# A two-layer hybrid trunk: high-low products 256 wide in one accumulator, each result read from PSUM once

## The diff under test

The three products all become 256 wide and go to the same 256 columns; both output tiles share one PSUM bank. ScalarE reads a finished half directly into its destination, with the SiLU or tanh where there is one; in the output projection VectorE reads it with the residual add.

```diff
                     for j in tiles:
-                        acc = ps[:, 2 * half + j, :]
+                        acc = ps[:, half, T * j:T * j + T]
...
+                        w_hi, w_lo = w2[:, s, kk, 0, :], w2[:, s, kk, 1, :]
+                        h_hi, h_lo = hb[:, k0 + k, 0, :], hb[:, k0 + k, 1, :]
+                        t = slice(P * j, P * j + P)
                         if tokens:
...
+                            products = ((h_hi[:, t], w_hi), (h_hi[:, t], w_lo), (h_lo[:, t], w_hi))
                         else:
...
-                        if k > 0:
-                            mm(acc[:, T:], a_lo, m_hi, start=False, stop=False, skip_group_check=True)
-                        last = mm(acc, a_hi, m_both, start=(k == 0), stop=(k == nk - 1), skip_group_check=True)
-                        if k == 0:
-                            last = mm(acc[:, T:], a_lo, m_hi, start=False, stop=False, skip_group_check=True)
+                            products = ((w_hi[:, t], h_hi), (w_hi[:, t], h_lo), (w_lo[:, t], h_hi))
+                        for i, (held, moved) in enumerate(products):
+                            last = mm(acc, held, moved, start=(k == 0 and j == 0 and i == 0),
+                                      stop=(k == nk - 1 and i == 2), skip_group_check=True)
...
-            def evac(h0, half, n_done, tiles=2):
+            def evac(half, n_done, dst, tiles=2):
                 act.wait_ge(chunk_done, n_done + W2)
-                act.wait_ge(acc_read, h0 + 2)
-                A(half_lo[:, 0:tiles, :], ps[:, 2 * half:2 * half + tiles, 0:T], ACT.Copy).then_inc(lo_copied, 1)
+                A(dst, ps[:, half, 0:T * tiles].rearrange("p (a t) -> p a t", t=T), ACT.Copy).then_inc(acc_read, 1)
...
                     def first_gates():
-                        evac(h0, 0, n0 + CH_HALF)
-
-                    def first_silu():
-                        act.wait_ge(acc_read, h0 + 3)
-                        A(gate[:, 0, :, :], gate[:, 0, :, :], ACT.Silu).then_inc(silu_ready, 1)
+                        act.wait_ge(chunk_done, n0 + (CH_HALF + W2))
+                        A(gate[:, 0, :, :], ps[:, 0, :].rearrange("p (a t) -> p a t", t=T),
+                          ACT.Silu).then_inc(acc_read, 1)
+                        act.wait_ge(acc_read, h_l + H_GATE + (g * 2 + 3))
+                        act.sem_inc(silu_ready, 1)
...
-                    evac(h0 + 1, 1, n0 + CH_PAIR)
-                    act.wait_ge(acc_read, h0 + 4)
-                    A(gate[:, 1, 0, :], gate[:, 1, 0, :], ACT.Silu).then_inc(silu_ready, 1)
-                    own.do(A(gs5[:, g, :], gate[:, 1, 1, :], ACT.Silu))
+                    act.wait_ge(chunk_done, n0 + (CH_PAIR + W2))
+                    A(gate[:, 1, 0, :], ps[:, 1, 0:T], ACT.Silu).then_inc(silu_ready, 1)
+                    A(gs5[:, g, :], ps[:, 1, T:], ACT.Silu).then_inc(acc_read, 1)
...
-            def evac(h0, half, dst, tiles=2):
-                dve.wait_ge(lo_copied, h0 + 1)
-                V.tensor_tensor(dst, half_lo[:, 0:tiles, :], ps[:, 2 * half:2 * half + tiles, T:],
-                                ALU.add).then_inc(acc_read, 1)
...
                 def out_end(i, h):
-                    z = zb[:, bass.ds(i * 4 + 2 * h, 2), :]
-                    evac(h_l + H_OUT + (i * 2 + h), h, z)
-                    dve.wait_ge(acc_read, h_l + H_OUT + (i * 2 + (h + 3)))
+                    dve.wait_ge(chunk_done, n_l + N_OUT + (i * CH_PAIR + (CH_HALF * (h + 1) + W2)))
                     dve.wait_ge(xold_loaded[h], l * 128 + (i * 16 + 16))
-                    V.tensor_tensor(z, z, gate[:, h, :, :], ALU.add).then_inc(outx, 1)
+                    V.tensor_tensor(zb[:, bass.ds(i * 4 + 2 * h, 2), :], gate[:, h, :, :],
+                                    ps[:, h, :].rearrange("p (a t) -> p a t", t=T), ALU.add).then_inc(outx, 1)
```

More of the change, by code:

```diff
@@ L38 @@
 H_GLU = H_GATE + 2 * G8
-H_OUT = H_GLU + 4
-H_LAYER = H_OUT + 16
+H_LAYER = H_GLU + 4
 Y_GLU = {3: 0, 5: 1, 6: 2, 7: 3, 9: 4, 10: 5, 13: 6, 14: 7}
@@ L84, in trunk @@
         gs5 = sb("gs5", [P, G8, T])
-        half_lo = sb("half_lo", [P, 2, T])
         gate = sb("gate", [P, 2, 2, T])
@@ L153, in trunk @@
         xold_loaded, x_stored, out_stored = [sem("xold_loaded0"), sem("xold_loaded1")], sem("x_stored"), sem("out_stored")
-        hi_ready, w2_ready, chunk_done = sem("hi_ready"), sem("w2_ready"), sem("chunk_done")
-        lo_copied, acc_read = sem("lo_copied"), sem("acc_read")
+        hi_ready, w2_ready, chunk_done, acc_read = sem("hi_ready"), sem("w2_ready"), sem("chunk_done"), sem("acc_read")
         squares_made, sx_ready, x_ready = sem("squares_made"), sem("sx_ready"), sem("x_ready")
@@ L273, in chunk @@
                     for j in tiles:
-                        acc = ps[:, 2 * half + j, :]
+                        acc = ps[:, half, T * j:T * j + T]
                         s = c % W2
+                        w_hi, w_lo = w2[:, s, kk, 0, :], w2[:, s, kk, 1, :]
+                        h_hi, h_lo = hb[:, k0 + k, 0, :], hb[:, k0 + k, 1, :]
+                        t = slice(P * j, P * j + P)
                         if tokens:
-                            a_hi, a_lo = hb[:, k0 + k, 0, P * j:P * j + P], hb[:, k0 + k, 1, P * j:P * j + P]
-                            m_both, m_hi = w2[:, s, kk, :, :].rearrange("p a c -> p (a c)"), w2[:, s, kk, 0, :]
-                        else:
-                            a_hi, a_lo = w2[:, s, kk, 0, P * j:P * j + P], w2[:, s, kk, 1, P * j:P * j + P]
-                            m_both, m_hi = hb[:, k0 + k, :, :].rearrange("p a c -> p (a c)"), hb[:, k0 + k, 0, :]
-                        if k > 0:
-                            mm(acc[:, T:], a_lo, m_hi, start=False, stop=False, skip_group_check=True)
-                        last = mm(acc, a_hi, m_both, start=(k == 0), stop=(k == nk - 1), skip_group_check=True)
-                        if k == 0:
-                            last = mm(acc[:, T:], a_lo, m_hi, start=False, stop=False, skip_group_check=True)
+                            products = ((h_hi[:, t], w_hi), (h_hi[:, t], w_lo), (h_lo[:, t], w_hi))
+                        else:
+                            products = ((w_hi[:, t], h_hi), (w_hi[:, t], h_lo), (w_lo[:, t], h_hi))
+                        for i, (held, moved) in enumerate(products):
+                            last = mm(acc, held, moved, start=(k == 0 and j == 0 and i == 0),
+                                      stop=(k == nk - 1 and i == 2), skip_group_check=True)
                 last.then_inc(chunk_done, 1)
@@ L499, in _ @@
                     if c % CH_HALF == 0:
-                        pe.wait_ge(acc_read, h_l + (H_OUT + c // CH_HALF + 1))
+                        pe.wait_ge(acc_read, h_l + (H_GLU + c // CH_HALF + 5))
                     if c == 6:
@@ L509, in _ @@
                 with pe.Fori(1, 8) as i:
-                    n0, h0 = n_l + N_OUT + i * CH_PAIR, h_l + H_OUT + i * 2
+                    n0, x0 = n_l + N_OUT + i * CH_PAIR, l * 16 + i * 2
                     for c in range(CH_PAIR):
                         if c % CH_HALF == 0:
-                            pe.wait_ge(acc_read, h0 + (c // CH_HALF + 1))
+                            pe.wait_ge(outx, x0 + (c // CH_HALF - 1))
                         chunk(n0, c, c // CH_HALF)
@@ L586, in _ @@
                         split_hi(c + 2, l * 32 + (c + 3))
+                    if c == CH_HALF - 1:
+                        act.wait_ge(x_stored, 16 * (16 * l + 1))
                     if c % CH_HALF == CH_HALF - 1:
-                        evac(h_l + c // CH_HALF, c // CH_HALF, n_l + (c + 1))
+                        h = c // CH_HALF
+                        evac(h, n_l + (c + 1), zb[:, 2 * h:2 * h + 2, :])
                 with act.Fori(1, 8) as i:
-                    n0, h0 = n_l + i * CH_PAIR, h_l + i * 2
+                    n0 = n_l + i * CH_PAIR
                     for c in range(CH_PAIR):
@@ L593, in _ @@
                         if c % CH_HALF == CH_HALF - 1:
-                            evac(h0 + c // CH_HALF, c // CH_HALF, n0 + (c + 1))
+                            h = c // CH_HALF
+                            evac(h, n0 + (c + 1), zb[:, bass.ds(i * 4 + 2 * h, 2), :])
                 for c in range(CH_PAIR):
                     hi(n_l + 8 * CH_PAIR, c)
-                    if c % CH_HALF == CH_HALF - 1:
-                        evac(h_l + (16 + c // CH_HALF), c // CH_HALF, n_l + (8 * CH_PAIR + c + 1), 2 - c // CH_HALF)
+                    if c == CH_HALF - 1:
+                        evac(0, n_l + (8 * CH_PAIR + c + 1), zb[:, KT:KT + 2, :])
+                    if c == CH_PAIR - 1:
+                        evac(1, n_l + (8 * CH_PAIR + c + 1), kg[:, :].unsqueeze(1), 1)
                 for c in range(2 * CH_PAIR):
@@ L601, in _ @@
                     if c % CH_HALF == CH_HALF - 1:
-                        evac(h_l + (H_V + c // CH_HALF), (c // CH_HALF) % 2, n_l + (N_V + c + 1))
+                        h = c // CH_HALF
```

(49 more changed lines are left out.)

## The computation

```python
for l in range(2):                       # D_MODEL 4096, 256 tokens, float32
    z = rms_norm(x, norm_g[l]) @ w_in[l]
    (s5_u, s5_gate, mla_cq, mla_ckv, mla_kr, mla_gate, gla_q, gla_k, gla_v,
     gla_glr, gla_gate, lru_u, lru_gate) = split_cols(z)
    # each of the four mixers: y = rms_norm(mixer(...)) * silu(gate)
    # s5_mixer ends with y * sigmoid(y @ w_glu + b_glu)
    y = concatenate([y_s5, y_mla, y_gla, y_lru], axis=-1)
    x = x + y @ w_out[l]
return rms_norm(x, final_g)
```

## Baseline

| | before |
|---|---|
| measured time, median of 3 | 3036.13 us |
| profiled execution: span | 3025.8 us |
| TensorE (PE) busy | 2907.6 us (96%), 16280 matmuls, granted clock 0.990 of full |
| weight loads (PEld) busy | 2460.9 us (81%), 16280 |
| VectorE (DVE) busy | 2025.1 us (67%) |
| ScalarE (ACT) busy | 1590.9 us (53%) |
| GpSimd (POOL) busy | 780.8 us (26%) |
| ScalarE copy of a half (L539), 128x512 | 116, mean 586 ns |
| VectorE add of the gate halves (L873) | 40, median 675 ns |

### Its profile

How to read it: one execution, slowest core, us unless ns; L and a number is a source line. 1 busy time by engine, 2 the same in 40 slices (tenths; PEclk the granted TensorE clock), 3 DMA queues, 4 the chain that set the end, 5 groups by cost and what they waited for, 6 DMA issues and landing times.

```text
span 3025.8 us, 55799 instructions
## 1 busy us (share of the span) xinstructions
PE 2907.6 (96%) x16280; PEld 2460.9 (81%) x16280; DVE 2025.1 (67%) x3280; ACT 1590.9 (53%) x2834; POOL 780.8 (26%) x797
## 2 busy tenths in 40 slices
PE   6999999999999998999999999999999999899997
PEld 5888888787778777888878888787778787688886
DVE  7555567787777777565565555767778787755555
ACT  5444455555555565444454444555555555554443
POOL 3000021344444433111120000214444444321110
PEclk9999999999999999999999999999999999999998
DMA  6766676445555446777756666665444455467675
GB/s 229 229 188 187 187 200 182 136 140 147 139 141 146 140 114 187 208 213 210 206 147 187 187 187 188 191 180 138 140 138 139 138 146 141 119 197 209 207 217 178
DMA packets 273937, 522.29 MB, mean 173 GB/s; under 512 B 30641, under 2 KB 31425, under 8 KB 272833
## 3 DMA queue, kind: packets, MB, share of 16 engines
q1 hardware_dynamic: 257216, 477.13, 55.1%
q10 hardware_dynamic: 16640, 44.18, 4.5%
HBM read 508.60 MB, written 16.78 MB: 174 GB/s over the span
## 4 chain that ended last, share of the span: by engine, by line
PE 37%; DVE 5%; issue 3%; POOL 3%; ACT 2%; DVEq 0%; ACTq 0%; POOLq 0%
PE ps L284 21%; PE ps L283 11%; PE ps L394 1%; DVE w L867 1%; POOL sx L1441 1%; DVE g L1131 1%; POOL nf L1444 1%; ACT w L533 1%; DVE yy L1137 0%; PE ps L407 0%; PE ps L403 0%; POOL ssq L1409 0%; DVE zb L1374 0%; PE ps L286 0%; POOL sx L1408 0%
## 5 line engine op out<-in xcount | busy, mean ns | idle before, releaser
L284 PE MATMUL ps<-hb,w 128*128 128x512 f32 x6464 | 2281.8, 397 | 6.1 <-POOL hb L1404 6.1
L867 DVE TENSOR_TENSOR w<-raw,w 128x512 fp32r<-128x512 f32 x1760 | 1301.0, 743 | 863.0 <-ACT w L533 855.6
L283 PE MATMUL ps<-hb,w 128*128 128x256 f32 x6250 | 1787.0, 286 | 18.9 <-DVE w L867 13.6
L533 ACT ACTIVATE w<-raw 128x512 fp32r<-128x512 f32 x1760 | 1104.1, 630 | 1047.0 <-PE ps L284 1041.3
L284 PEld LDWEIGHTS ps<-hb,w 128*128 128x128 f32 x6464 | 1212.6, 189 | 279.6 <-issue 6.7
L283 PEld LDWEIGHTS ps<-hb,w 128*128 128x128 f32 x6250 | 1182.5, 189 | 79.5 <-issue 31.9
L1450 POOL TENSOR_TENSOR xx<-g,tab 128x512 f32<-128x512 f32 x64 | 95.5, 1492 | 368.9 <-DVE g L1131 366.9
L1420 POOL TENSOR_TENSOR ssq<-zb 128x256 f32<-128x256 f32 x4 | 3.9, 968 | 723.5 <-DVE zb L873 723.3
L1521 POOL TENSOR_TENSOR nf<-zb 128x256 f32 (+1 forms) x60 | 51.8, 863 | 533.6 <-DVE zb L1338 528.1
L284 PE MATMUL ps<-w,hb 128*128 128x512 f32 x512 | 179.2, 395 | 0.1
L1441 POOL TENSOR_SCALAR sx<-kc,pg 128x256 f32<-128x256 f32 x64 | 96.3, 1505 | 218.8 <-ACT tab L634 151.3
(11 more groups left out here) (287 smaller groups left out, 2391.6 us busy)
## 6 DMA issues: line engine op xcount, KB each, us to landing
raw<-in_w SPq DMA_DIRECT2D x1763, 256.0 KB, 2.8
mlaw<-in_mlaw ACTq DMA_DIRECT2D x16, 768.0 KB, 4.2
mlaw<-in_mlaw ACTq DMA_DIRECT2D x16, 512.0 KB, 4.5
gate<-xres ACTq DMA_DIRECT2D x32, 256.0 KB, 4.4
xres<-zb ACTq DMA_DIRECT2D x32, 256.0 KB, 3.7
mixw<-in_mixw ACTq DMA_DIRECT2D x16, 384.0 KB, 3.1
zb<-in_x SPq DMA_DIRECT2D x8, 512.0 KB, 7.1
xres<-in_x SPq DMA_DIRECT2D x4, 1024.0 KB, 6.0
```

Of the source, the lines that this page charges most:

```text
L283: mm(acc[:, T:], a_lo, m_hi, start=False, stop=False, skip_group_check=True)
L284: last = mm(acc, a_hi, m_both, start=(k == 0), stop=(k == nk - 1), skip_group_check=True)
L533: A(w2[:, d, :, 0, :], raw[:, s, :, :], ACT.Copy).then_inc(hi_ready, 1)
L867: V.tensor_tensor(w2[:, d, :, 1, :], raw[:, s, :, :], w2[:, d, :, 0, :].bitcast(F), ALU.subtract).then_inc(w2_ready, 1)
```

## Measured

Change in run time: +0.65%.

The change makes the kernel slower: 3053.9 us (median of 4 runs, 3053.14 to 3056.49) against 3034.9 us (median of 4 runs on the same chip, 3032.75 to 3036.74). The ratio is 1.0065, 95% interval 1.0051 to 1.008, or 19 us more. The profiled execution has a span of 3054.7 us, where before it was 3025.8.

What follows compares the result with a forecast made beforehand. TensorE was taken to bound the kernel, with the split costing about nothing. Gains of 10 us in the gate loop, 2.9 at layer ends and perhaps 1 elsewhere made 14: 3036 - 14 = 3022 us, range 3003 to 3038.

Steps and rivals of the forecast that it cites:

- TensorE bounds the kernel: Whole kernel: TensorE is busy 96% of the span, while ScalarE and VectorE spend much of theirs waiting for it.
- A 256-wide product costs half a 512-wide one: TensorE's stream: time goes by columns, 0.11 to 0.12 us against 0.24 us, so splitting the 512-wide product costs about nothing.
- In the input and output projections nothing moves: Input and output projections: VectorE and ScalarE keep ahead there, so no time was expected to change.
- The evidence for that step: Trace before: a 256-wide product followed by another with its own load starts it after 0.11 to 0.12 us.
- The strongest way to the other side: TensorE's queue, half as many instructions again: 4 ns on 12 products of 1760 chunks, 84 us, near 3106 us; slower 0.13.
- The gate loop gives 10 us back: Gate loop: about half of one VectorE add plus some hand-over comes back in 16 iterations, 16 x 0.6 = 10 us.
- The ends of the layers give 2.9 us: End of each layer: the copy and add ahead of the residual add leave the chain, 1.4 us each, together 2.9 us.
- The start of the GLU and the ends of the halves give 1 us: Start of the GLU and ends of the halves: perhaps 1 us more gained.

## Review

### Why the prediction was wrong

The prediction was 3022 us, 14 us faster; measured were 3053.9 against 3034.9 us, 19 us slower. The main cause is the third weight load and product for each output tile and contraction step. With the 512-wide product split alone, and nothing else changed, the kernel took 3080.77 us against 3034.15 us, 46.6 us more. With the new reads alone it took 3005.84 us, 28.3 us less. The two give 18.3 us, nearly the measured 19.

Below, a tile step is what the three products of one output tile and one contraction step take, by start times in the steady stream. Times of stages and pauses are read from the profiles, where the whole difference is 28.9 us and not 19, because the profiled execution of before was a quick one.

- *TensorE bounds the kernel.* Right: it was busy 96% of the span before and 97% after, and the input projection grew by 10.9 and 9.6 us in the profiles, about what its products cost more (1120 times 10.2 ns, 11.4 us).
- *A 256-wide product costs half a 512-wide one also where another weight load follows, since a load already hides behind 256 columns; so the split is free.* This is the step that failed. With the split a tile step became 360 ns instead of 349.8, and each of its products 120.0 ns. Before, one of two loads fell beside a 512-wide product of some 234 ns. In the new stream there is a load for every 120 ns, and loads of 128 columns came no closer than 113 ns on average where the moving columns were halved, or 111 to 112 ns where a product moved a single column. So a load is nearly as long as the 256-wide product beside it and has next to no room. With two of the three loads cut to 64 columns, the same number of instructions took 3013.51 us (one run); with 32 columns, 3015.25 us, and a tile step took 350 ns again, as before. So the length of the loads sets the loss, or the width of the products' output, which these edits narrowed too; it is not the number of instructions, and not the shared bank (separate banks: 3055.84 us). Why a product takes 120 ns, and neither the 113 of the loads nor the 116.7 with short loads, stays open.
- *In the input and output projections nothing moves.* This rests on the same step and failed with it: the two input projections grew by 10.9 and 9.6 us, the two output projections by 10.7 and 7.2 us.
- *The evidence for that step.* It was two consecutive 256-wide products between 512-wide ones, with times given to 0.01 us. A difference of 3.4 ns a product (360 - 349.8, over three) can't be seen in 0.11 and 0.12, yet it stands in 3 x 6976 products: 71 us, before what the gate loop absorbs. The count of instructions in a long stretch of before would have given the cost of a product to 1%, but of the old mixture only.
- *The strongest way to the other side: shorter distances can't be kept up, 4 ns on each product, 84 us.* The size was nearly right, 3.4 ns, and it happened. The reason given, more instructions in the queue, was not it: as many instructions with short loads took 347 to 353 ns a tile step. And its total was too high, because it left out that the gain is independent of it, and that the gate loop hides half: with the split alone the gate loops grew by 4.0 and 5.4 us where the products cost 10.4 more in each.
- *The gate loop gives 10 us back, since VectorE runs late there.* Right in kind and too small for the reads alone: with them the two loops were 16.4 us shorter. In the whole change, where the products cost more as well, they were 11.4 us shorter. With the reads alone, TensorE's wait for the S5 state in the first fell from 13.8 to 8.2 us. How the rest of the 8.0 us of that loop divides among the waits for weights and at the ends of iterations was not taken apart.
- *The ends of the layers give 2.9 us, 1.4 each.* Right for the end of the program: from the last low part on 1.9 us are gone, and the residual add starts 0.11 us behind the last product, where a 0.61 us copy and a 0.70 us add preceded it. Too much for the end of the first layer, where the pause in the large products went from 12.3 to 11.5 us.
- *The start of the GLU and the ends of the halves give 1 us.* Too little: at the start of the GLU alone the pause became 2.7 and 1.8 us shorter.

The Trainium skill, "TensorE: Matmul & The Clock Gate", section "Back-to-back issue gap", says that in a stream of weight loads and matmuls the spacing is set by both operations. That agrees: 120 ns with full loads, 115.6 to 117.8 with shorter ones. Its table of gaps there, for isolated matmuls, has 262 cycles for 256 columns, 109 ns at 2.4 GHz; no stream here reached that, 115.6 ns being the shortest mean, and the measurement decides. Its section "LDWEIGHTS (loading the stationary operand)" gives columns / 1.2 in ns, which would be 107 ns for 128; here the loads came 113 ns apart at full clock. The recorded lengths agree in the difference: in the run with short loads, 188 ns with 128 columns and 134 with 64, 54 ns less.

### What to carry to other kernels

Count weight loads as well as columns: three 256-wide products with three loads took 360 ns where a 256- and a 512-wide one with two loads cost 350, though the columns are the same. Where a load is about as long as the product beside it, cutting a wide product in two is no free exchange for a simpler read-out, and a small loss in each step outweighs what is won at the edges. Measure a change of instruction widths alone first. Here the two halves of the change could not be had apart: the reads alone were worth 28.3 us, but only with two of the three products left out of the result, since one read can take them all only when they stand in the same columns, and that is what the split, at 46.6 us, was for. And read a busy share of loads with care: it was 150.00 of 150 us both at 360 ns for the three products and, with shorter loads, at 353.

### What the hardware showed that was not expected

**TensorE stayed at its low clock through whole stages although it never waited in them.** In the run with half the moving columns (second and third product of each tile 128 wide, with full loads), the input projections took 718.2 us each instead of 415. Two windows of it: start and end, length, busy time of PE, PEld, DVE, ACT and POOL with the counts in brackets, then clock, DMA share and GB/s.

```profile
200.00:300.00 100.00, 100.00 (x471) 100.00 (x470) 27.02 (x39) 25.60 (x41) 0.00 (x0) 1.00 0.36 104
1600.00:1750.00 150.00, 150.00 (x706) 150.00 (x705) 42.59 (x61) 36.91 (x59) 8.71 (x12) 0.50 0.37 112
```

In the second stretch the granted clock is 0.50, the 1.2 GHz level; steps were 107, 213 and 320 ns there, where they were 60, 113 and 167 ns at full clock, and the three products of a tile step took 640 ns instead of 340. The first stretch has the same rate, 4.71 products in a us, and the same steps, so it ran at that level too, although its column says 1.00: the records of the clock begin in this trace only at 771 us, where the steps become fast. TensorE was busy for all of both stretches, and no wait of it is on record in them. By its steps it was at the low level from its first product at 32 us to 771 us, and at full clock for most of the gate loop. Near the end of that loop, between two waits of 1.7 and 1.5 us, the clock fell at 1423 us. It came back from 1437 to 1454 us, and once more from 1491 to 1498 us, where a wait of 1.7 us lies just before the first product of the output projection. Then it stayed at 0.50 to 2870 us, through the output projection and the next input projection. What distinguishes the stages that stay slow is open; in no other run here did a stage of chunks stay at 0.50.

**A load of 128 columns is about as long as 256 moving columns, at both levels.** At the low one the steps are even. These are products of the kernel before, at a granted clock of 0.50 (start us, us, instruction):

```profile
1523.07 0.63 PE L284 MATMUL ps<-hb,w 128*128 128x512 f32 x1
1523.49 0.41 PE L283 MATMUL ps<-hb,w 128*128 128x256 f32 x1
1523.71 0.63 PE L284 MATMUL ps<-hb,w 128*128 128x512 f32 x1
```

By start times the 512-wide product took 427 ns and the 256-wide one 213 ns, 640 together. In the kernel after each product at that level took 213 ns, so the three took 640 again: there the third load cost nothing. With one-column products the full loads came 213 ns apart. At 2.4 GHz it was 113 ns for a load and 116.0 to 120.0 ns for a 256-wide product. So a product 256 wide is just at the edge of hiding a load.

**At full clock every stream took at least 8% more than half the time of the low clock.** Half of the 640 ns would be 320 ns for the 768 columns of a tile step. The shortest tile steps measured were 346.7 ns, with two of the three loads cut to 64 columns, in the input projection of layer 2 alone, and 350 ns, with two full loads or with one full and two quarter loads. The excess grows with the columns (233.8 ns for 512, 116.0 for 256) rather than with the instructions. Its cause was not looked for.
